# A hybrid encoder layer on eight cores: the source layout of the input projection's weights in HBM

**Profiler page.** One profiled execution on the slowest core, in us unless ns is written; L12 is line 12 of the kernel. 1 busy time (PEld: TensorE's weight loads), 2 busy tenths in 40 slices (PEclk: granted clock), 3 DMA queues, 4 the chain that ended last, 5 costly groups with the idle time before them and its releaser, 6 DMA issues.

```text
span 2041.6 us, 66457 instructions; the slowest of 8 cores (2009.4 to 2041.6 us)
## 1 busy us (share of the span) xinstructions
PE 1753.6 (86%) x22332; PEld 1353.8 (66%) x22397; DVE 1717.2 (84%) x3859; ACT 1096.4 (54%) x2353; POOL 1103.5 (54%) x1881
## 2 busy tenths in 40 slices
PE   1258899999999999999999999999999999999973
PEld 1246677777777677777776677777777777777651
DVE  2357899999899899999999899998899999999872
ACT  1134456655565556655565556655566555665531
POOL 1025555566655665556655655556655556555641
PEclk9579999999999999999999999999999999999986
DMA  8951222121221222121222222212222122221112
GB/s 170 176 146 43 63 64 56 51 64 44 64 64 45 62 64 64 47 61 44 63 64 51 62 64 64 51 56 53 54 64 55 53 64 64 64 48 39 43 43 68
DMA packets 40813, 131.57 MB, mean 64 GB/s; under 512 B 4640, under 2 KB 10144, under 8 KB 40480
## 3 DMA queue, kind: packets, MB, share of 16 engines
q1 hardware_dynamic: 31120, 93.24, 15.2%
q0 software_dynamic: 9360, 34.08, 10.4%
HBM read 91.52 MB, written 35.79 MB: 62 GB/s over the span
## 4 chain that ended last, share of the span: by engine, by line
PE 39%; DVE 25%; issue 18%; ACT 6%; POOL 5%; DMA 5%; DVEq 1%; SPq 0%; POOLq 0%; ACTq 0%
PE ps_pP L541 25%; DMA sb_xres<-w_in 4%; DVE sb_accq L931 3%; DVE sb_tm L986 3%; DVE sb_acc L948 3%; DVE sb_rv L1017 2%; PE ps_pT L643 2%; DVE sb_xres L1078 2%; DVE sb_qm L983 2%; PE ps_pL L628 2%; POOL sb_GTs L1199 2%; ACT sb_ov L847 2%; POOL sb_GTi L1194 1%; DVE sb_ssk L964 1%; ACT sb_pq L832 1%
## 5 line engine op out<-in xcount | busy, mean ns | idle before, releaser
L541 PE MATMUL ps_pP<-sb_hT,sb_w_in_bf 128*128 128x256 bf16 (+1 forms) x8448 | 1002.1, 274 | 73.9 <-DVE sb_w_in_bf L887 49.5
L541 PEld LDWEIGHTS ps_pP<-sb_hT,sb_w_in_bf 128*128 128x128 bf16 x8448 | 798.7, 99 | 197.3 <-issue 95.1
L931 DVE SCALAR_TENSOR_TENSOR sb_accq<-sb_pre,sb_prm,sb_accq 128x256 f32<-128x256 f32 (+1 forms) x1188 | 511.9, 497 | 8.8 <-POOL sb_accq L1137 5.1
L1137 POOL TENSOR_SCALAR sb_accq<-sb_pre,sb_prm 128x256 f32<-128x256 f32 (+1 forms) x396 | 192.0, 496 | 248.4 <-ACT sb_pre L791 248.2
L860 ACT ACTIVATE sb_yt<-ps_pO 128x512 f32<-128x512 f32 x65 | 38.9, 598 | 356.9 <-PE ps_pO L739 356.9
L791 ACT COPY sb_pre<-ps_pP 128x512 f32<-128x512 f32 (+1 forms) x198 | 114.8, 580 | 144.0 <-PE ps_pP L541 143.7
L832 ACT CAST sb_pq<-ps_pL 128x512 bf16<-128x512 f32 (+1 forms) x325 | 177.4, 546 | 8.4 <-PE ps_pL L633 2.9
L948 DVE SCALAR_TENSOR_TENSOR sb_acc<-sb_ua,sb_prm,sb_acc 128x256 f32<-128x256 f32 (+1 forms) x264 | 159.7, 665 | 1.8 <-POOL sb_acc L1152 0.7
L1005 DVE TENSOR_TENSOR sb_tm<-ps_pT,sb_tm 128x256 bf16<-128x256 f32 x260 | 109.2, 420 | 47.6 <-PE ps_pT L643 45.0
L798 ACT ACTIVATE sb_qkvT<-sb_accq 128x512 bf16<-128x512 f32 (+1 forms) x198 | 124.0, 626 | 40.4 <-DVE sb_accq L931 39.4
L643 PE MATMUL ps_pT<-sb_tm,sb_pq 64*64 64x64 bf16 x2600 | 99.1, 195 | 51.0 <-DVE sb_xres L1078 46.1
(11 more groups left out here) (176 smaller groups left out, 3648.6 us busy)
## 6 DMA issues: line engine op xcount, KB each, us to landing
sb_xt<-xp SPq DMA_DIRECT2D x32, 1024.0 KB, 5.1
sb_xres<-xp POOLq DMA_DIRECT2D x64, 512.0 KB, 5.6
yp<-sb_xres SPq DMA_DIRECT2D x64, 512.0 KB, 2.6
sb_xres<-w_in SPq DMA_DIRECT2D x22, 512.0 KB, 8.2
sb_yt<-w_in SPq DMA_DIRECT2D x10, 512.0 KB, 8.3
sb_xres<-w_out SPq DMA_DIRECT2D x5, 512.0 KB, 7.0
sb_yt<-w_out SPq DMA_DIRECT2D x3, 512.0 KB, 5.5
sb_xres<-sg SPq DMA_DIRECT2D x4, 256.0 KB, 4.8
```

What stands on the lines that cost most here:

```text
L541: ins = e.matmul(bank(kind, b, k)[:, hf * nt(b):(hf + 1) * nt(b)], lhsT=w_in_bf[:, kk, c * 128:(c + 1) * 128], rhs=hT[b % 2][:, kk, 0:nt(b ...
L931: e.scalar_tensor_tensor(out=av[:, c], in0=pv[:, c, :, j:j + ln], scalar=cqw_t[:, c0 + c, j:j + 1], in1=av[:, c], op0=ALU.mult, op1=ALU.ad ...
L1137: e.tensor_scalar(out=av[:, c], in0=pv[:, c, :, 0:ln], scalar1=cqw_t[:, c0 + c, 0:1], scalar2=0.0, op0=ALU.mult, op1=ALU.add).then_inc(s[" ...
```

**Old kernel.**

| what | value |
|---|---|
| time, median of 3 runs | 2041.54 us (2040.75 to 2042.75) |
| the profiled execution, its own time | 2043.16 us |
| its span on the slowest core (core 2) | 2041.6 us |
| spans of cores 0, 1, 3, 4, 5 | 2040.6, 2039.2, 2038.4, 2037.8, 2039.0 us |
| spans of cores 6 and 7 | 2021.0 and 2009.4 us |
| busy on core 2: TensorE, VectorE | 1753.6 us (86%), 1717.2 us (84%) |
| share of the chain that ended last | TensorE 39%, VectorE 25%, DMA of w_in 4% |
| last w_in piece issued: core 2, core 6, core 7 | at 107.1, 93.6, 83.7 us |
| issue to landing of a w_in piece, median: core 2, core 6, core 7 | 8.2, 6.5, 5.5 us |

**Computes.**

```python
h    = RMSNorm_pre(x)
proj = h @ w_in                 # w_in: 1024 x 4104 (float32 in HBM)
# columns of proj: [B_a | C_a | X_a | Z_a | qkv_pre | Z_g | a_dec | b_beta]
y_a  = B_a * conv3_causal(C_a * X_a) * silu(Z_a)
q, k, v = silu(conv4_causal(qkv_pre)); q, k L2-normalised per head
S_t  = exp(g_t) (I - beta_t k_t k_t^T) S_{t-1} + beta_t k_t v_t^T ; o_t = q_t^T S_t / sqrt(dk)
y_g  = RMSNorm_head(o) * silu(Z_g)
y    = x + RMSNorm_post(concat(y_a, y_g) @ w_out)   # w_out: 1024 x 1024
```

**Modification.** The host stores the first 4096 columns of w_in as 32 pieces of 128 x 1024 in the order of loading, so each piece is one run of 512 KB in HBM. Before, a piece was 128 rows of 4096 bytes, each 16,416 bytes behind the last (4104 float32 columns). What lands on the core, the number and order of the loads, the staging buffers and all waits are the same.

```diff
-    w_in = din("w_in", [D, DP])
+    w_in = din("w_in", [32, 128, 1024])
...
                 c0, k = WBLK[i // 8] * 1024, i % 8
-                return w_in[k * 128:(k + 1) * 128, c0:c0 + 1024], w_in_bf[:, k, c0:c0 + 1024], k
+                return w_in[i], w_in_bf[:, k, c0:c0 + 1024], k
...
+    w_main = f(w[:, 0:4096].reshape(8, 128, 4, 1024).transpose(2, 0, 1, 3)[WBLK]).reshape(32, 128, 1024)
...
-            "prm": prm, "w_in": w, "w_ab": w_ab, ...
+            "prm": prm, "w_in": w_main, "w_ab": w_ab, ...
```

More of the change, by code:

```diff
@@ L1274, in make_in_maps @@
             "sg": f(state_gdn[0, mine]),
-            "prm": prm, "w_in": w, "w_ab": w_ab, "w_out": f(w_out[0]), "ln_post": f(ln_post[0]), "cst": cst,
+            "prm": prm, "w_in": w_main, "w_ab": w_ab, "w_out": f(w_out[0]), "ln_post": f(ln_post[0]), "cst": cst,
         })
```

**Outcome.** Faster: a run takes 1.5% less time than it did.

The kernel with the new layout takes 2010.85 us (median of 6 runs), beside 2042.44 us for the kernel before on the same chips (median of 6 runs, the first three among them): ratio 0.9847, 95% interval [0.9833, 0.9862], so 31.6 us or 1.5% faster. Instructions and their order are the same on every engine (the page of before counts 65 fewer, matmuls that are missing from the records of that core), and so is the number of DMA packets.

A forecast was written before the change was run, and what follows sets the result against it. TensorE and VectorE bound the whole span, but w_in loads bound 28 to 116 us. Eleven rounds x 2.2 us give 24 us, taken as 26 us off 2041.5: 2015 us predicted, range 1998 to 2043 us.

The forecast's parts named there:

- That the loads bound the kernel in this stretch: From 28 to 116 us, loads of w_in bound the kernel; core 2 loops eleven times, a piece landing in about 8.2 us.
- the eleven that the prediction took: Rounds of core 2's loop: landing about 8.2 us, VectorE conversion 0.77 us, buffer reused three places later.
- The size of the gain in loading: w_in landings of about 6 us instead of 8.2; eleven rounds give back 11 x 2.2 = 24 us.
- other work between them: VectorE's other work in the w_in loop, said to take some of the 24 us; no size given.
- That an earlier end of loading reaches the end of the kernel: After the w_in loads, nothing later has slack for a loading gain, so it reaches the end in full.
- The prediction's own step from 24 to 26 us: From 24 us gained in the w_in loop, 26 us taken off 2041.5, about 2015 us.
- That the scattered source was a good part of the cost: In the w_in loads, the scattered source is a good part of the 8.2 us landing; about 6 us without it.
- some 400 GB/s for contiguous sources right behind the w_in loads: Core 2's rate with w_out pieces and token rows in flight, against 175 GB/s before; part of that is contention.
- The strongest way to the other side: In w_in loads, what eight cores can read at once limits, whatever the layout: stays at 2041 us; same 0.25, slower 0.10.
- Its slower variant: Contiguous w_in pieces read in step crowd the same memory: landings 8.6 us, loop 4.4 us longer, about 2047 us; slower 0.10.

**Why the prediction was right in its sum and wrong in its cause.**

**The main cause of the measured outcome.** From 28.8 to 116.2 us the kernel before waits for the float32 pieces of w_in, whose rows lie 16,416 bytes apart in HBM. On six of the eight cores of the profiled execution half of the 4 KB packets then took over 200 ns, with a mean near 355 ns; in the new layout the mean is near 216 ns. The slowest core moved 175 GB/s with its DMA engines full (60 to 90 us), and moves 253 GB/s after (30 to 60 us). The last piece lands 28.0 us sooner on the slowest core (88.2 us against 116.2), and the kernel ends 31.6 us sooner (2010.85 us against 2042.44).

**That the loads bound the kernel in this stretch: right.** The chain had a wait for a landing and a conversion of 0.77 us over and over, ten times by a count of the whole chain and not the eleven that the prediction took, with waits of 5.5 to 9.5 us (7.9 on average, where the prediction took 8.2 for each); after, they are 4.0 to 6.8 us.

**The size of the gain in loading: right, a little small.** The prediction put a landing at 6 us where it was 8.2, and the gain at 24 us. Landings came to a median of 5.3 us and the loop gave 22.8 us: ten waits on landings shorter by 2.5 us on average (54.1 us in all against 79.1), less 2.3 us of other work between them, which the prediction named and then took off nothing for. So one round too many and too small a gain in each offset each other, which is luck. A term that the prediction lacked added 5.2 us: the small loads behind the first three pieces came in sooner, and on the chain the loop begins only behind work that waits for them. The last of them was there 4.5 us sooner, 4.0 of it because SyncE took about 0.7 us for each issue ahead of it where it had taken 1.5 to 2.1. Why the issues are shorter was not traced.

**That an earlier end of loading reaches the end of the kernel: right.** It was read from cores 6 and 7, which issued their last piece 13.5 and 23.4 us earlier and ended 20.6 and 32.2 us earlier, a gain of 1.4 to 1.5 times the lead. After, 28.0 us became 30.6 us in the span of the slowest core. The prediction's own step from 24 to 26 us had no working, and the 2.6 us more were not traced. TensorE's granted clock averaged 0.967 before and 0.977 after on that core, but in the first 100 us behind the last piece it is hardly different (0.86 and 0.93 in the two halves before, 0.78 and 1.00 after).

**That the scattered source was a good part of the cost: wrong, and here a step of the prediction failed.** The prediction took the rows of a piece, spread over 2 MB, to be slow to read as such. With rows scattered 16,448, 16,640 or 20,512 bytes apart the kernel took 2010.7, 2011.9 and 2010.9 us, as with whole runs of 512 KB. The evidence used for it, some 400 GB/s for contiguous sources right behind the w_in loads (379 on average over the last 22 of those 40 slices), was taken while other cores loaded less, and the most frequent packet duration is 159 ns in every layout, scattered or not. The profile of before already spoke against it: core 7 read the same scattered rows with a median landing of 5.5 us.

**The start address of a row: also not the cause.** With all rows 16,384 bytes apart the kernel took 2014.0 us, and 2014.7 us when each started 32 bytes off; compact pieces with rows 4128 bytes apart took 2010.7 us. The Trainium skill says in DMA: Bandwidth & Descriptors, section How a descriptor splits into AXI transactions, that a transfer which does not start at a multiple of 256 bytes begins its first transaction at the boundary below and pays for the unused bytes. As an estimate from this rule, a row of 4096 bytes then takes 17 transactions instead of 16, the last a short one. The runs here show no loss from it, the 4128-byte pieces having packets of 208 to 217 ns and the aligned ones 209 to 222.

**The strongest way to the other side: wrong as to layout.** The rival said that eight cores reach what can be read at once, whatever the layout. From 30 to 60 us the eight cores moved 1520 GB/s together before and 2053 GB/s after (sums of the cores' rates). Its slower variant, 2047 us from landings of 8.6 us, added 4.4 us to 2041.5, which makes 2045.9.

**What it was instead, as far as the runs show it.** It is the row distance, with what hangs on it, the distance between the pieces in flight and the size of the array. A kernel with a fresh copy of the array at 16,416 bytes took 2042.0 us, so which copy is read does not matter; 32 bytes more per row gave everything back (2010.7 us), and 64 bytes more only part of it (2024.6 and 2026.8 us in two executions, packets of up to 298 ns on two cores and 215 to 248 on the others). And the loss comes by pairs of neighbouring cores. In 37 executions at 16,416 bytes both cores of a pair ended after 2026 us in 59 of 148 pairs, both before it in 88, and which pairs are hit changes from one execution to the next. So that cores 6 and 7 loaded faster in the profile of before is no property of theirs: in another execution of the same layout theirs was the pair that was hit, at 174 GB/s per core. A pair that is not hit so hard still loses: one of its cores ends near 2019 us, and the three executions without a slow pair took 2021.3 to 2022.7 us. By these three, some 11 of the 31 us are lost at this distance without a slow pair, and some 20 more as soon as one pair is slow. The Trainium skill states in HBM Reference, section Specifications (TRN2), that the two cores of a pair share one HBM domain of about 716 GB/s. The pairwise losses agree with a shared memory, but a slow pair drew only 2 x 174 = 348 GB/s, and cores 6 and 7 drew 261 + 253 = 514 GB/s in the new layout (30 to 60 us), so its bandwidth was not used up. That the reads of the two cores get in each other's way fits this, and no run tests it. The Trainium skill also reports, in DMA: Bandwidth & Descriptors, section Latency and other measured facts, that in copies between HBM tensors row distances that are powers of two, from 512 KiB up, lower the rate, and that 4 KiB of padding gave the full rate back at 4 MiB. In these loads the power of two, 16,384 bytes, cost 3 us and its neighbour 16,416 cost 31, so padding by 32 bytes made it worse.

**Open.** Why 16,416 and 16,480 bytes are slow and 16,448 and 20,512 are not was not found; no run shows how addresses fall on the parts of the memory. The size of the array changed with the distance in nearly every layout, and no run changed the size at 16,416 bytes, so a part of the size or of where the arrays come to lie is not excluded. How much 16,480 bytes cost rests on two executions. Nor is it shown what decides in an execution which pair is hit: the moment at which the two cores start, or where their arrays lie. That two cores of a pair must load at once for the loss was read from the spans and not tested with one core idle.

**What to carry to other kernels.**

When the DMA engines are full and the rate is low, look at the duration of single packets and at all cores before explaining it: a mean of 355 ns, where most packets elsewhere take 159 ns, says that something holds packets up, and slowness that comes by pairs of cores and moves between executions is no property of one core. Try the row distance of the source first, by a few columns of padding or by pieces in the order of loading; 32 bytes per row were worth 1.5% here, and pieces one behind the other were as fast as any layout tried. On several cores the slowest one counts, so a loss that hits each pair in four executions of ten (59 of 148) shows in nine of ten (34 of 37).

**What was not expected of the hardware.**

- A row distance of 16,448 instead of 16,416 bytes, in the same matrix with the same loads, took the kernel from 2040.4 to 2010.7 us.
- Rows that start at odd multiples of 32 bytes cost nothing that these runs can measure (2014.7 against 2014.0 us at 16,384 bytes), and neither do rows scattered over 2 MB or more per piece as such (2010.7 to 2011.9 us for three scattered layouts).
- The spans of neighbouring cores fall in two groups at the bad distance: both near 2037 to 2040 us, or one near 2008 and the other near 2019 us (medians over 59 and 88 pairs). In the new layout all cores ended between 2001 and 2011 us.
